# A hybrid decoder layer on eight cores: decays a head later, blocks stored in the keys' phase, sub-keys by ScalarE's queue, and idle products at the start

**Profiler page.** How to read it: one execution, slowest core, us unless ns; L and a number is a source line. 1 busy time by engine, 2 the same in 40 slices (tenths; PEclk the granted TensorE clock), 3 DMA queues, 4 the chain that set the end, 5 groups by cost and what they waited for, 6 DMA issues and landing times. The chain is left out here.

```text
span 1129.9 us, 11476 instructions; the slowest of 8 cores (1116.1 to 1129.9 us)
## 1 busy us (share of the span) xinstructions
PE 837.9 (74%) x4118; PEld 601.1 (53%) x4118; DVE 664.5 (59%) x1368; ACT 269.0 (24%) x569; POOL 249.8 (22%) x228
## 2 busy tenths in 40 slices
PE   3899679897899989999999876995344634443454
PEld 2686557785788868888888645981011111011111
DVE  6864365643253114666666743856768586777566
ACT  4585344532132122222221401110101010110000
POOL 1000122110333220000000100556243433424210
PEclk9999989998699998999999988997666767766668
DMA  9708243414521424555455898799999999999995
GB/s 290 271 37 303 77 105 135 142 57 111 215 86 66 152 96 154 181 184 184 182 186 182 273 335 298 231 330 330 337 343 328 343 343 336 333 343 339 331 338 206
DMA packets 56056, 257.51 MB, mean 228 GB/s; under 512 B 14368, under 2 KB 18752, under 8 KB 27200
## 3 DMA queue, kind: packets, MB, share of 16 engines
q0 software_dynamic: 18432, 134.23, 34.8%
q1 hardware_dynamic: 29264, 112.33, 28.6%
q10 hardware_dynamic: 8304, 10.23, 3.4%
HBM read 247.31 MB, written 9.45 MB: 227 GB/s over the span
## 5 line engine op out<-in xcount | busy, mean ns | idle before, releaser
L377 PE MATMUL bank<-act_hi,w_hi 128*128 128x512 f32 x384 | 163.0, 424 | 13.7 <-DVE w_lo L362 12.8
L377 PE MATMUL bank<-act_lo,w_hi 128*128 128x512 f32 x384 | 161.7, 421 | 0.0
L2311 PE MATMUL bank<-w_raw,mixes 128*64 128x512 f32 x144 | 89.7, 764 | 95.3 <-ACT mixes L2356 68.0
L377 PE MATMUL bank<-act_hi,w_lo 128*128 128x512 f32 x384 | 159.9, 416 | 0.0
L2311 PE MATMUL bank<-act_hi_raw,mixes 128*64 128x512 f32 x112 | 77.9, 840 | 96.2 <-ACT mixes L2356 67.3
L403 PEld LDWEIGHTS bank<-act_own,w_raw 128*128 128x128 f32 x768 | 111.2, 203 | 15.0 <-ACT pre_q L1828 5.1
L403 PE MATMUL bank<-act_own,w_raw 128*128 128x64 f32 (+1 forms) x768 | 110.6, 279 | 6.4 <-ACT pre_q L1828 5.0
L2311 PEld LDWEIGHTS bank<-w_raw,mixes 128*64 128x64 f32 x144 | 22.7, 172 | 160.4 <-issue 82.9
L2311 PEld LDWEIGHTS bank<-act_hi_raw,mixes 128*64 128x64 f32 x112 | 18.8, 186 | 150.1 <-issue 75.7
L377 PEld LDWEIGHTS bank<-act_hi,w_hi 128*128 128x128 f32 x384 | 75.3, 196 | 29.8 <-issue 17.7
L377 PEld LDWEIGHTS bank<-act_hi,w_lo 128*128 128x128 f32 x384 | 75.7, 197 | 14.6 <-issue 1.2
(11 more groups left out here) (372 smaller groups left out, 1549.2 us busy)
## 6 DMA issues: line engine op xcount, KB each, us to landing
w_raw<-in_w_values SPq DMA_DIRECT2D x24, 1024.0 KB, 7.0
w_raw<-in_w_att SPq DMA_DIRECT2D x16, 1024.0 KB, 7.5
w_raw<-in_w_mem_kv SPq DMA_DIRECT2D x8, 1024.0 KB, 12.2
w_raw<-in_w_keys SPq DMA_DIRECT2D x8, 1024.0 KB, 10.0
w_raw<-in_w_mix SPq DMA_DIRECT2D x8, 1024.0 KB, 5.8
w_raw<-in_w_out SPq DMA_DIRECT2D x6, 1024.0 KB, 6.9
w_raw<-in_peer_wq SPq DMA_DIRECT2D x6, 1024.0 KB, 25.9
act_lo_raw<-in_peer_wq SPq DMA_DIRECT2D x4, 1024.0 KB, 19.8
```

Of the source, the lines that this page charges most:

```text
L377: mm = pe.matmul(out, w, x, start=(m == 0), stop=(m == SPLIT_MM - 1))
L2311: mm = pe.matmul(bank[0:OWN, 4 + d, :], mixes[:, e % RING, :], cols(V_PLACES[e % V_SLOTS][0], d), start=False, stop=(e == STEPS - 1))
```

**Timings so far.**

| what | value |
|---|---|
| median of the three runs | 1135.34 us |
| the profiled execution's own time | 1131.89 us |
| its span | 1129.9 us (core 2; the cores from 1116.1 to 1129.9) |
| mean granted clock of TensorE, by core | 0.859 to 0.870 |
| busy share of the span: PE, DVE, ACT, POOL | 74%, 59%, 24%, 22% |
| moved by DMA | 257.51 MB, mean 228 GB/s |
| of it gathered by indirect DMA | 134.23 MB |

**Reference program.**

```python
def reference(x, mem, ...):
    h = layer_norm(x, ln_emb_w, ln_emb_b)
    mix = mixing_block(h, mem, ...)
    h = layer_norm(DEEPNORM_ALPHA * h + mix, ln1_w, ln1_b)
    ffn = peer_ffn(h, peer_wq, peer_keys1, peer_keys2, peer_u, peer_v)
    return layer_norm(DEEPNORM_ALPHA * h + ffn, ln2_w, ln2_b)

def mixing_block(h, mem, ...):
    gdn_qkv, gdn_z, gdn_a, gdn_b, sb_qkv, mem_q = split(h @ w_in)
    q, k, v = silu(causal_conv(gdn_qkv, conv_w))      # 8 heads; q, k divided by their norms
    g = -exp(a_log) * softplus(gdn_a + dt_bias)       # log decay of each token and head
    beta = sigmoid(gdn_b)
    # chunks of tokens: decay = exp(g_i - g_j) with g summed along the chunk
    # lower = strict_lower((k * beta) @ k.T * decay); the inverse of (I + lower) is applied to
    # beta * v and beta * k; a state of 128x128 goes from chunk to chunk
    o_gdn = gated_delta_rule_chunked(q, k, v, g, beta)
    o_sb = stick_breaking_attention(q_sb, k_sb, v_sb)  # 4 heads
    o_mem = softmax(qm @ mk.T) @ mv                    # 4 heads over 256 memory tokens
    return concat(o_gdn, o_sb, o_mem) @ w_out

def peer_ffn(h, wq, keys1, keys2, u, v):
    # 8 heads: scores of the two halves of a query with 128 sub-keys each, the best 16 of each,
    # the best 16 of their 256 pairs; rows of u and v are gathered by these indices
    return sum_e gate_e * gelu(u_e . x) * v_e
```

**Modification.**

- `embed`: TensorE makes 22 products of the identity with ones into an otherwise unused bank, after the masks are made and before the first rows are normalized.
- `delta_keys`: `log_run` has two tiles. ScalarE (before: SP) stores the run rows and loads the runs of heads 0 and 1 right behind `take(1)`. Decays and lows of a head are made one head later; head 2 makes those of heads 0 and 1. VectorE no longer waits for ScalarE's exponential of the runs. tanh(h) comes right behind the split of a unit. GpSimd masks head h-1 before the norms of head h. Two lower pieces come before the silu, one behind the norms and one behind the columns (before: one, one, two). The three positions of TensorE's smaller products go from 16, 28, 30 (28, 40, 42 in head 1) to 14, 34, 36.
- Behind each store of `low` SP stores its four diagonal blocks of 32x32, and VectorE waits for all five before it writes the next lows. `attention` loads the blocks with one DMA, and SP issues the first `w_att` unit ahead of it. Three loads of value units stand among the stores of the inverses.
- `delta_values`, last heads: the high split of the last mix unit comes before the square of the queries, and its lower pieces before the last two steps of a convolution. Low slots and high splits of the output weights wait for the last values' projection and not for all split units before them.
- `mix_out`: ScalarE issues the load of the sub-keys.

The core of the diff:

```diff
-            sp.wait_ge(self.s_split_used, ORDER[OUT0])
+            self.wait_used(sp, LAST_V)
...
-            act.wait_ge(self.s_split_used, max(ORDER[OUT0], n + 1 - HI_RING))
+            act.wait_ge(self.s_split_used, max(ORDER[LAST_V] + 1, n + 1 - HI_RING))
...
             pe.wait_ge(s_cut, 6)
+            for i in range(RUN_IN):
+                pe.matmul(core.bank[:, BANKS + 3, 0:P], core.ident[:, :], core.ones[:, :], start=True, stop=True)
             pe.wait_ge(s_normed, MB)
...
-        log_run, decay = sb("log_run", [P, T]), sb("decay", [P, 2, T])
+        log_run, decay = sb("log_run", [P, 2, T]), sb("decay", [P, 2, T])
...
-        BETA_AT, KK_AT, TURN_AT = 16, 28, 30
+        BETA_AT, KK_AT, TURN_AT = 14, 34, 36
...
         def load_runs(eng, h):
...
+            if h > 1:
+                eng.wait_ge(s_diff, h - 1)
+                eng.wait_ge(s_exp_run, h - 1)
+            eng.dma_start(log_run[:, h % 2, :].rearrange("p (b n) -> p b n", b=TB), rows.partition_broadcast(P)).then_inc(s_log_run[h % 2], 16)
...
             def keep_low(h):
                 sp.wait_ge(s_low, h + 1)
                 sp.dma_start(dram["lows"][h], core.low[:, :]).then_inc(core.s_lows, 16)
+                for b in range(SQUARES):
+                    rows, cols = slice(b * SQUARE, (b + 1) * SQUARE), slice(b * SQUARE, (b + 1) * SQUARE)
+                    sp.dma_start(dram["diagonals"][h, b].rearrange("n k i -> k n i"), blocks(core.low[:, :])[rows, :, cols]).then_inc(core.s_lows, 16)
...
-                    dve.wait_ge(core.s_lows, 16 * h)
+                    dve.wait_ge(core.s_lows, 16 * (SQUARES + 1) * h)
...
-            decays(0)
-            for h in range(1, GH):
+            conv(1)
+            lower(2)
+            silu(1)
+            lower(2)
+            norms(1)
+            columns(1)
+            for h in range(2, GH):
                 more = h + 2 <= GH
                 conv(h)
+                if h == 2:
+                    decays(0)
+                decays(h - 1)
                 if more:
-                    lower(1)
+                    lower(2)
                 silu(h)
-                decays(h)
+                if h == 2:
+                    lows(0)
                 lows(h - 1)
                 norms(h)
                 if more:
                     lower(1)
                 columns(h)
-                lower(2 if more else PIECES)
+                if more:
+                    lower(1)
+            decays(GH - 1)
+            lower(PIECES)
             lows(GH - 1)
...
-            sp.wait_ge(core.s_lows, 16 * GH)
-            for h in range(GH):
-                for b in range(SQUARES):
-                    sp.dma_start(block_rows(h, b), block_source(dram["lows"], h, b)).then_inc(s_blocks, 16)
-            for c in range(ATT0 + RAW, VAL0 + 2):
+            core.load_unit(sp, ATT0 + RAW)
+            sp.wait_ge(core.s_lows, 16 * (SQUARES + 1) * GH)
+            sp.dma_start(squares.rearrange("p k i -> p (k i)"), dram["diagonals"].rearrange("h b n k i -> (h b n) (k i)")).then_inc(s_blocks, 16)
+            for c in range(ATT0 + RAW + 1, VAL0 + 2):
                 core.load_unit(sp, c)
...
-            sp.dma_start(keys[:, :, :], dram["peer_keys"].rearrange("p (s k) -> p s k", s=2)).then_inc(s_keys, 16)
             core.load_unit(sp, UNITS - 1)
...
         def _(act):
+            act.dma_start(keys[:, :, :], dram["peer_keys"].rearrange("p (s k) -> p s k", s=2)).then_inc(s_keys, 16)
```

More of the change, by code:

```diff
@@ L1093, in decays @@
                 d = decay[:, h % 2, :]
-                chain.link(dve.tensor_tensor(blocks(d), blocks(log_run[:, :]), over_columns(column(G_RUN, h)), ALU.subtract))
+                chain.link(dve.tensor_tensor(blocks(d), blocks(log_run[:, h % 2, :]), over_columns(column(G_RUN, h)), ALU.subtract))
                 dve.tensor_scalar(d, d, 0.0, None, ALU.min).then_inc(s_diff, 1)
@@ L1207, in _ @@
                 pool.tensor_tensor(blocks(d), blocks(d), over_blocks(strict[:, :]), ALU.mult).then_inc(s_masked, 1)
+            inv_norms(0)
+            pool.wait_ge(s_strict, 1)
+            inv_norms(1)
+            cut(0)
+            for h in range(2, GH):
+                cut(h - 1)
+                inv_norms(h)
+            cut(GH - 1)
 def attention(core):
@@ L1868, in turn @@
                 take(h + 1, V)
-                square(h + 1)
                 if h + 2 == GH:
                     core.split_hi(act, unit(GH - 1, M_U))
+                square(h + 1)
                 take(h + 1, Z)
```

84 lines of the change are left out of this document (47 added, 37 removed).

**Outcome.** Run time went down by 3.3%.

The changed kernel took 1098.37 us (median of four runs, 1096.86 to 1146.05) against 1135.64 for the kernel before: a ratio of 0.9674, 95% interval 0.9646 to 0.9701, 37 us. The prediction was 1098.0. The profiled execution took 1096.86 us, 35.0 less than the one shown of before. That the sum came out so close is partly luck: two of its terms were off by about 3.5 us each, with opposite signs, and on the mean of the cores the forecast is 2 us off. The stages show it. In this table each figure is the mean over the eight cores of the time between the starts of two instructions, from the traces of the two profiled executions.

What follows compares the result with a forecast made beforehand. Indirect DMA gathers of the experts' rows bound the end, with TensorE leading ahead of routing. Gains 11 + 16.5 + 1.2 + 6.1 = 34.8 off 1131.9 give 1097.1, plus 0.9 makes 1098 us; range 1088 to 1111.

Steps and rivals of the forecast that it cites:

- Keys' phase: Delta_keys: decays a head later end the stall for `turned`; 11 us gained, from 7 to 15.
- two slow periods of 16.5 us: Keys' phase: two periods took 16.5 us, not 14.9; with shorter waits one might keep its clock, gaining 1.6 us.
- net of -0.4 a head: Keys' phase after projection 4: mask -1.1, one lower piece fewer -0.65, later turn of keys +1.4; 2.0 us over five heads.
- Attention: Attention's start: weights loaded ahead of blocks remove the wait for `sv` and slow products; 16.5 us gained, 11.5 to 18.
- Tail: End of the values: lower pieces before conv V(2,3) shrink the longest wait, 3.3 us; 1.2 gained, from 0 to 3.
- Sub-keys: Routing: loaded by ScalarE's queue, sub-keys land before the products need them; 6.1 us gained, from 0 to 6.7.
- Run-in: Kernel start: 22 extra products fall in idle time and change nothing; 0 us, from -1.7 to +1.7.
- A: Keys' phase: five stores a head land one after another and hold up VectorE's lows; slower, 1242 us; chance 0.03.
- B: Routing: sub-keys come no sooner, as the DMA engines are busy whoever issues; 1104 us; chance 0.12.
- C: Keys' phase: head 2's doubled work eats the gain, projection 4 starts only 5 us sooner; 1105 us; chance 0.12.
- D: Attention: the wait for `sv` goes but the next weights are late, half of 16.5 us lost; 1106 us; chance 0.08.
- E: Ahead of the gathers: DMA-bound weights from 640 us swallow the 28.7 us gained earlier; 1127 us; chance 0.04.

Runs made afterwards that it cites:

- run at the old places: Changed kernel with TensorE's small products of the keys' phase back at places 16, 28, 30: 0.9668, 1092.5 us.
- run with SP's units held back: Against a variant without block stores, with old places and earlier head 0 decays and third run load: SP's value weights wait for head 0's inverse, lows, keys; about 1075 us.
- the first unit alone: Kernel before with one edit, the first unit of the attention's weights loaded ahead of the 32 loads of blocks: 0.9872, 14.5 us less.

**Why the prediction came out.**

*Keys' phase: -14.7 where -11 was forecast.* The steps up to projection 4 come out on the slowest core: no wait for `turned`, a wait of lows(1) for stores that land behind the third run load, projection 4 at 153.26. Inside them two errors cancel: the run load was issued at 138.8 and landed at 145.9 (forecast 141 and 149), and the last store landed 3.3 us behind it, not 1. The mis-sized step is the one on what follows. From projection 4 to the attention the slowest core of the changed kernel takes 85.9 us, that of before 88.9, so 3.0 less, where the sum had made it 1.5 more. I let one of the two slow periods of 16.5 us stay, and both went (14.4 each, so 1.6 more). The last projection, from 228.3 us in the kernel before, was slow as well (granted clock 0.88), which the sum left out; it went from 14.4 to 12.9. The slow clock behind projection 4 cost 16.7 - 14.4 = 2.3 and not 2.9, and the phase's end got 1.6 longer (13.2 us from the plain products to the attention, 11.6 before) and not 2.2. The net of -0.4 a head was right: 14.9 to 14.4. It hid a loss and a gain, and the run at the old places shows the loss at its forecast size. That the stall for `turned` went is read from the trace; which of the edits in this phase it needs (ScalarE's order, the runs loaded earlier, the decays a head later) wasn't tried apart.

*Attention: -15.6, forecast -16.5.* The mechanism holds, but the cause is narrower than the change: one unit ahead of the blocks. Blocks stored in the keys' phase, the larger part of the edit, are worth nothing to TensorE and cost about 3 us there.

*Start of the values: +3.4, a term that the sum didn't have.* ScalarE's loads at the phase's start land later than before (`ends_in` 10.8 us after its issue on the mean of the cores, 9.1 before), and VectorE's first work, which waits for them, starts 1.9 us later. The other half lies behind it, where the mean granted clock of the stage is 0.72 and was 0.77. The run with SP's units held back shows that these make the loads late and that 5.7 us are to be had there; it doesn't show why the change made it worse. Counted from each core's own start, the cores come to this phase closer together than before (within 6.4 us, 10.5 before), so they may take bandwidth from each other, but that wasn't tried apart. Part of the 3.4 is spread: in the run without products at the start, which leaves this phase as it is, the stage is 34.1.

*Tail: the wait forecast to shrink did, from 3.3 to 2.7, and a new one of 2.3 stands beside it.* The 1.2 us of the forecast aren't there: the old order is as long, within 0.2.

*Sub-keys: -7.4, forecast -6.1;* against the changed kernel with the old queue the stage is 9.3 shorter.

*Run-in: nothing, as forecast,* and for the reason given: the clock didn't stay up through the idle time.

The rivals: A didn't come, and three times the stores bring only its beginning; B is refuted by the landings; C was priced at a projection 4 only 5 us sooner, and it was 12.3; D falls with the first unit alone; E falls, since all that was gained ahead of the routing reached the first gather. Not tried apart, beside the edits of the keys' phase: the earlier wait `LAST_V` for the output weights, and the three loads of value units among the stores of the inverses.

**What to carry to other kernels.**

When a wait goes because several edits land together, try the smallest of them alone: here one line of queue order gave what a new table in memory was built for. A small store or load takes the time of the transfers that were issued ahead of it and are still under way, so place it where none is, or give it a queue of its own, before counting descriptors. Look at several cores before a wait is explained: on the slowest one alone the later run load seemed only to harm. And look for a part of a faster version that loses time by itself; the places of the small products were one.

**What the runs showed of the hardware that was not expected.**

- A 256 KB load spread over the partitions in 512-byte runs holds up what is stored behind it. A store of `low` landed 5.0 us after its issue behind one and in 2.3 later; on eight cores it landed 1.3 to 3.2 us behind the load. Small stores issued just behind such a load landed with it, 7.3 to 7.5 us after their issue; issued up to a microsecond ahead of it they landed after 1.5 to 3.0, but for one whose issue lasted 1.49 us, past that of the load (8.7).
- Four stores of 16 KB in 128-byte runs, with no run load beside them, landed 1.5 to 1.8 us after their issue, at 0.43 to 0.46 us each; the store of 256 KB just ahead of them landed in 2.0. The Trainium skill ("DMA: Bandwidth & Descriptors", "Specifications") puts transfers under 512 bytes below line rate; stores this small are no test of a rate, and no penalty shows in their landings.
- Products without use ahead of the first work raised the granted clock, on core 0 from 8.1 us, and didn't keep it up: TensorE stood idle from 11.0 us on, from 14.9 the clock was 0.50, and the first turning products ran at that level.
